# Encoder block on eight cores: q and k over three banks, squares of the decay on ScalarE, near key tiles spread over a chunk, copied sums, and another order of the first loads

**Profile.** One profiled execution on the slowest core, in us unless ns is written; L12 is line 12 of the kernel. 1 busy time (PEld: TensorE's weight loads), 2 busy tenths in 40 slices (PEclk: granted clock), 3 DMA queues, 4 the chain that ended last, 5 costly groups with the idle time before them and its releaser, 6 DMA issues.

```text
span 5133.3 us, 68392 instructions; the slowest of 8 cores (5099.3 to 5133.3 us)
## 1 busy us (share of the span) xinstructions
PE 4003.6 (78%) x26388; PEld 2080.0 (41%) x26388; DVE 1831.1 (36%) x2636; ACT 2159.6 (42%) x2653; POOL 820.6 (16%) x658
## 2 busy tenths in 40 slices
PE   4777599996967477749999786830599899899998
PEld 2333255554423243325555532310244444444444
DVE  4776433332122467753323212259511111111111
ACT  4666488886121366648888712110011111111111
POOL 1333100000302033320000030200121211211211
PEclk9989799998978699879999997955799999999999
DMA  5322100002734422210000083551299999999997
GB/s 103 50 48 48 47 15 29 29 15 30 80 88 74 122 46 50 46 55 15 29 15 29 12 82 92 70 126 30 53 164 172 168 170 172 169 171 170 168 172 122
DMA packets 374877, 429.51 MB, mean 84 GB/s; under 512 B 230688, under 2 KB 232992, under 8 KB 374560
## 3 DMA queue, kind: packets, MB, share of 16 engines
q0 software_dynamic: 338416, 311.49, 42.5%
q1 hardware_dynamic: 36144, 113.64, 6.3%
HBM read 602.26 MB, written 83.95 MB: 134 GB/s over the span
## 4 chain that ended last, share of the span: by engine, by line
PE 66%; DVE 13%; ACT 9%; issue 7%; DMA 2%; another core or an unknown queue 1%; POOL 1%; SPq 0%; DVEq 0%; ACTq 0%; POOLq 0%
PE pb L322 20%; PE psp L322 18%; PE pb L1182 9%; PE pb L749 9%; PE psp L729 5%; ACT E_u L786 3%; PE psp L737 2%; DVE idxu_u L1218 1%; DVE vals_u L1216 1%; DVE work_u L1221 1%; PE psp L430 1%; ACT rsb_u L491 1%; PE psp L738 1%; ACT rsb_u L494 1%
## 5 line engine op out<-in xcount | busy, mean ns | idle before, releaser
L786 ACT ACTIVATE E_u<-psp,far_t_u 128x1024 bf16<-128x1024 f32 x1024 | 1073.0, 1131 | 212.2 <-PE psp L738 154.0
L749 PE MATMUL pb<-Vh_u,E_u 128*128 128x129 bf16 x8192 | 647.6, 228 | 28.7 <-DVE dif_u L826 28.7
L749 PEld LDWEIGHTS pb<-Vh_u,E_u 128*128 128x128 bf16 x8192 | 513.6, 101 | 193.2 <-issue 175.1
L322 PE MATMUL psp<-xgT_u,gu_u 128*128 128x512 bf16 x2048 | 485.2, 391 | 69.2 <-DMA gu_u<-w_up_e 68.2
L729 PE MATMUL psp<-qT_u,kT_u 64*128 64x512 bf16 x2048 | 409.0, 391 | 134.9 <-DVE strip_lo_u L807 58.8
L322 PE MATMUL pb<-xgT_u,gu_u 128*128 128x512 bf16 x2048 | 467.0, 381 | 0.0
L1182 PE MATMUL pb<-dn_u,hgT_u 128*128 128x512 bf16 x2048 | 453.3, 381 | 3.5 <-DVE hgT_u L1251 3.5
L322 PEld LDWEIGHTS psp<-xgT_u,gu_u 128*128 128x128 bf16 x2048 | 203.6, 100 | 325.9 <-issue 96.4
L322 PEld LDWEIGHTS pb<-xgT_u,gu_u 128*128 128x128 bf16 x2048 | 202.1, 99 | 247.7 <-issue 10.8
L1182 PEld LDWEIGHTS pb<-dn_u,hgT_u 128*128 128x128 bf16 x2048 | 199.2, 98 | 239.1 <-issue 10.4
L1196 ACT ACTIVATE silu_u<-pb 128x512 f32<-128x512 f32 x128 | 76.4, 597 | 456.6 <-PE pb L322 456.6
(11 more groups left out here) (173 smaller groups left out, 5732.2 us busy)
## 6 DMA issues: line engine op xcount, KB each, us to landing
gu_u<-w_gate_e POOLq DMA_DIRECT2D x64, 1024.0 KB, 37.1
gu_u<-w_up_e POOLq DMA_DIRECT2D x64, 1024.0 KB, 48.6
dn_u<-w_down_e POOLq DMA_DIRECT2D x64, 1024.0 KB, 34.1
xb_u<-x SPq DMA_DIRECT2D x32, 512.0 KB, 4.5
xres_u<-x SPq DMA_DIRECT2D x32, 512.0 KB, 3.9
wpc_u<-w_in POOLq DMA_DIRECT2D x64, 256.0 KB, 5.3
out<-hbuf_u SPq DMA_DIRECT2D x32, 512.0 KB, 2.6
v_scr<-vst_u SPq DMA_DIRECT2D x16, 516.0 KB, 2.7
```

The lines of the kernel that those rows point to most:

```text
L322: ins = P.e.matmul(bank, l, r, start=(i == 0), stop=(i == n - 1))
L749: ins = P.e.matmul(o_reg(m, t), Eb[u % NEB][:, m * 512 + t * 128:m * 512 + (t + 1) * 128], Vh[h % 2][:, kc, :], start=(kc == 0 and i % 3 = ...
L786: A.e.activation(out=Eb[u % NEB][:], in_=spair[u % 2][:], func=AF.Exp, bias=far_t[:, col:col + 1]).then_inc(ACc.sem, ACc.up(("exp", s, u)))
```

**Timings so far.**

| | us |
|---|---|
| median of 3 runs | 5128.66 |
| the runs | 5125.77 to 5512.57 |
| the profiled execution | 5134.89 |
| its span on the slowest core (1) | 5133.3 |

**Reference program.**

```python
xn = rmsnorm(h, g_mix)
proj = xn @ w_in                      # (B, 2048, 7168): q, k, v, x_lru, y_lru, two gates
q, k = rmsnorm(q, g_q), rmsnorm(k, g_k)          # over 64 columns
p = softmax(q k^T * 64**-0.5 + rel_bias[bucket(key - query)])    # 8 heads x 2 maps
o = (p[0] - lam * p[1]) @ v           # 128 columns a head
branch_a = rmsnorm(o, g_subln) * (1 - lam_init) @ w_proj_attn

xc = conv(x_lru, width 4) + conv_b
# for the forward and the backward direction:
r, i = sigmoid(xc @ w_r + b_r), sigmoid(xc @ w_i + b_i)
a = exp(-8 * r * softplus(-lambda))
h_dir = scan(a, sqrt(1 - a * a) * i * xc)        # h[t] = a[t] h[t-1] + ...
branch_r = (h_fwd + h_bwd) * gelu(y_lru) @ w_proj_lru

h = h + (sigmoid(gate_a) * branch_a + sigmoid(gate_r) * branch_r) @ w_out
hn = rmsnorm(h, g_ffn)
h = h + experts(hn)                   # 16 experts, each takes the 256 best tokens of a sequence
```

**Patch.**

- The pieces of q and k go over banks 4, 5 and 6; the sums of squares use bank 7 alone.
- The x projection of the next channel is cut in two halves that come after the first two pieces of q, and its copies are cut likewise.
- The squares of the decay are taken by ScalarE, no longer by GpSimd.
- In attention the key tiles of a chunk come in another order: near tiles at places 2, 4, 6 and so on, far tiles between them.
- The product of a tile with v always comes one step after its exp; before, the first four of a chunk came late, together.
- The sums in banks 4 to 6 are copied to `ob`, bank by bank, and the next chunk waits for a bank's copy and not for the combined result.
- There are 8 exp buffers and no longer 6.
- The constants are loaded by ScalarE's queue, the loads of x on SyncE's queue do not wait for them, and the arithmetic on them comes just ahead of the first lru stage.

```diff
@@ -162,13 +162,13 @@
         ln_half = sb(es, "ln_half", [128, 1], F32)
 
 
-        def sp_const():
-            for o, i in ((gmix_b[:], g_mix_d.partition_broadcast(128)), (gffn_b[:], g_ffn_d.partition_broadcast(128)),
-                         (gq2[:], g_q_d), (gk2[:], g_k_d), (gsub_b[:], g_subln_d.rearrange("a b -> (a b)").partition_broadcast(128)),
+        def act_const_ld():
+            A.e.dma_start(out=gmix_b[:], in_=g_mix_d.partition_broadcast(128)).then_inc(c_gm.sem, c_gm.up("all", 16))
+            for o, i in ((gffn_b[:], g_ffn_d.partition_broadcast(128)), (gq2[:], g_q_d), (gk2[:], g_k_d), (gsub_b[:], g_subln_d.rearrange("a b -> (a b)").partition_broadcast(128)),
                          (lam_t[:], lam_d.rearrange("a d -> (a d)").partition_broadcast(128)),
                          (far_t[:], far_d), (convw[:], conv_w_d), (convb[:], conv_b_d), (gbias[:], gate_b_d),
                          (nlogc[:], lru_lambda_d)):
-                Y.e.dma_start(out=o, in_=i).then_inc(c_sp.sem, c_sp.up("all", 16))
+                A.e.dma_start(out=o, in_=i).then_inc(c_sp.sem, c_sp.up("all", 16))
 
         def pool_const():
...
@@ -187,6 +187,8 @@
             V.e.memset(blk_bf[64:128, 64:128], 1.0).then_inc(DVc.sem, DVc.up("blk"))
             V.wait_ge(POc, "ident")
             V.e.tensor_copy(out=ident_bf[:], in_=ident_f[:]).then_inc(DVc.sem, DVc.up("ident"))
+
+        def dve_const():
             V.wait_ge(c_sp, "all")
...
@@ -369,12 +371,6 @@
             G.wait_ge(PEc, ("y", s, 0, 1))
             load(wy, d_wy, 4096, 1)
             for c in range(8):
-                for dr in range(2):
-                    if c > 0:
-                        G.wait_ge(DVc, ("lru", s, c - 1))
-                    G.wait_ge(ACc, ("a", s, c, dr))
-                    G.e.tensor_tensor(out=tb[dr][:], in0=ra[dr][:], in1=ra[dr][:], op=ALU.mult).then_inc(
-                        POc.sem, POc.up(("a2", s, c, dr)))
                 if c + 1 < 8:
                     G.wait_ge(PEc, ("v", s, c, 3))
...
@@ -402,14 +398,13 @@
                     Y.e.dma_start(out=scr, in_=st[:]).then_inc(d.sem, d.up((s, c), 16))
 
         def pe_lru(s):
-            def x_proj(c):
+            def x_proj(c, hf):
                 P.wait_ge(d_wx, (s, c))
-                for hf in range(2):
-                    if c > 0:
-                        P.wait_ge(ACc, ("th", s, c - 1, 1, 1, hf))
-                    for i in range(2):
-                        ins = mm8(spair[hf][:, chunk(i)], [(wx[:, dc, :], xnT[:, dc, chunk(2 * hf + i)]) for dc in range(8)])
-                    ins.then_inc(PEc.sem, PEc.up(("x", s, c, hf)))
+                if c > 0:
+                    P.wait_ge(ACc, ("th", s, c - 1, 1, 1, hf))
+                for i in range(2):
+                    ins = mm8(spair[hf][:, chunk(i)], [(wx[:, dc, :], xnT[:, dc, chunk(2 * hf + i)]) for dc in range(8)])
+                ins.then_inc(PEc.sem, PEc.up(("x", s, c, hf)))
 
             def y_proj(c, tc):
                 hf = tc // 2
...
@@ -446,56 +441,72 @@
             def qk_proj(h, j):
                 w, d = (wq, d_wq) if j < 4 else (wk, d_wk)
                 P.wait_ge(d, (s, h))
-                if j >= 2:
-                    P.wait_ge(DVc, ("qk", s, h, j - 2))
-                else:
+                if j >= 3:
+                    P.wait_ge(DVc, ("qk", s, h, j - 3))
+                elif j < 2:
                     P.wait_ge(DVc, ("vcp", s, h, 2 + j))
-                mm8(banks[4 + j % 2], [(w[:, dc, :], xnT[:, dc, chunk(j % 4)]) for dc in range(8)]).then_inc(
+                elif h > 0:
+                    P.wait_ge(DVc, ("qk", s, h - 1, 5))
+                mm8(banks[4 + j % 3], [(w[:, dc, :], xnT[:, dc, chunk(j % 4)]) for dc in range(8)]).then_inc(
                     PEc.sem, PEc.up(("qkp", s, h, j)))
 
             def qk_sums(h, j):
                 P.wait_ge(ACc, ("sq", s, h, j))
-                if j >= 2 or h > 0:
-                    P.wait_ge(ACc, ("rs", s, h, j - 2) if j >= 2 else ("rs", s, h - 1, 6 + j))
-                P.e.matmul(banks[6 + j % 2], blk_bf[:], sqb[j % 2][:], start=True, stop=True).then_inc(
+                if j > 0 or h > 0:
+                    P.wait_ge(ACc, ("ln", s, h, j - 1) if j > 0 else ("ln", s, h - 1, 7))
+                P.e.matmul(banks[7], blk_bf[:], sqb[j % 2][:], start=True, stop=True).then_inc(
                     PEc.sem, PEc.up(("blk", s, h, j)))
 
-            x_proj(0)
+            x_proj(0, 0)
+            x_proj(0, 1)
             for tc in range(4):
                 y_proj(0, tc)
             for c in range(8):
                 for i, (dr, gate) in enumerate(((0, 0), (0, 1), (1, 0), (1, 1))):
                     gates(c, dr, gate)
                     v_proj(c, i)
-                if c + 1 < 8:
-                    x_proj(c + 1)
+                more = c + 1 < 8
                 qk_proj(c, 0)
-                for j in range(8):
-                    if j + 1 < 8:
-                        qk_proj(c, j + 1)
-                    qk_sums(c, j)
-                    if 2 <= j < 6 and c + 1 < 8:
-                        y_proj(c + 1, j - 2)
+                qk_proj(c, 1)
+                if more:
+                    x_proj(c + 1, 0)
+                qk_sums(c, 0)
+                qk_proj(c, 2)
+                qk_sums(c, 1)
+                if more:
+                    x_proj(c + 1, 1)
+                for j in range(3, 8):
+                    qk_proj(c, j)
+                    qk_sums(c, j - 1)
+                    if j < 7 and more:
+                        y_proj(c + 1, j - 3)
+                qk_sums(c, 7)
 
         def act_lru(s):
             def qk_square(h, j):
                 A.wait_ge(PEc, ("qkp", s, h, j))
                 if j >= 2:
                     A.wait_ge(PEc, ("blk", s, h, j - 2))
-                A.e.activation(out=sqb[j % 2][:], in_=banks[4 + j % 2], func=AF.Square).then_inc(ACc.sem, ACc.up(("sq", s, h, j)))
+                A.e.activation(out=sqb[j % 2][:], in_=banks[4 + j % 3], func=AF.Square).then_inc(ACc.sem, ACc.up(("sq", s, h, j)))
 
             def qk_rsqrt(h, j):
                 A.wait_ge(PEc, ("blk", s, h, j))
                 if j >= 2 or h > 0:
                     A.wait_ge(DVc, ("qk", s, h, j - 2) if j >= 2 else ("qk", s, h - 1, 6 + j))
-                A.e.activation(out=rsb[j % 2][:], in_=banks[6 + j % 2], func=AF.Ln, bias=eps64[:, 0:1]).then_inc(
+                A.e.activation(out=rsb[j % 2][:], in_=banks[7], func=AF.Ln, bias=eps64[:, 0:1]).then_inc(
                     ACc.sem, ACc.up(("ln", s, h, j)))
                 A.wait_ge(ACc, ("ln", s, h, j))
                 A.e.activation(out=rsb[j % 2][:], in_=rsb[j % 2][:], func=AF.Exp, scale=-0.5).then_inc(
                     ACc.sem, ACc.up(("rs", s, h, j)))
 
+            def decay_square(c, dr):
+                A.wait_ge(ACc, ("a", s, c, dr))
+                if c > 0:
+                    A.wait_ge(DVc, ("lru", s, c - 1))
+                A.e.activation(out=tb[dr][:], in_=ra[dr][:], func=AF.Square).then_inc(ACc.sem, ACc.up(("a2", s, c, dr)))
+
             def root_ln(c, dr):
-                A.wait_ge(POc, ("a2", s, c, dr))
+                A.wait_ge(ACc, ("a2", s, c, dr))
                 A.e.activation(out=tb[dr][:], in_=tb[dr][:], func=AF.Ln, scale=-1.0, bias=one_c[:, 0:1]).then_inc(
                     ACc.sem, ACc.up(("l", s, c, dr)))
 
@@ -525,27 +536,32 @@
                     A.e.activation(out=ra[dr][:], in_=ra[dr][:], func=AF.Exp, scale=nlogc[:, dr, c:c + 1],
                                    bias=nlogc[:, dr, c:c + 1]).then_inc(ACc.sem, ACc.up(("a", s, c, dr)))
                 qk_square(c, 0)
-                for j in range(8):
+                qk_square(c, 1)
+                decay_square(c, 0)
+                qk_rsqrt(c, 0)
+                root_ln(c, 0)
+                qk_square(c, 2)
+                qk_rsqrt(c, 1)
+                root_exp(c, 0)
+                qk_square(c, 3)
+                qk_rsqrt(c, 2)
+                decay_square(c, 1)
+                root_ln(c, 1)
+                qk_square(c, 4)
+                qk_rsqrt(c, 3)
+                root_exp(c, 1)
+                for j in range(4, 8):
                     if j + 1 < 8:
                         qk_square(c, j + 1)
                     qk_rsqrt(c, j)
-                    if j == 0:
-                        root_ln(c, 0)
-                    elif j == 1:
-                        root_exp(c, 0)
-                    elif j == 2:
-                        root_ln(c, 1)
-                    elif j == 3:
-                        root_exp(c, 1)
 
         def dve_lru(s):
-            def x_copy(c):
-                for hf in range(2):
-                    V.wait_ge(PEc, ("x", s, c, hf))
-                    if c > 0:
-                        V.wait_ge(DVc, ("conv", s, c - 1, 3))
-                    V.e.tensor_copy(out=xpad[:, 2 + hf * 1024:2 + (hf + 1) * 1024], in_=spair[hf][:]).then_inc(
-                        DVc.sem, DVc.up(("xpad", s, c, hf)))
```

(98 more changed lines are left out.)

**Forecast.** The prediction took waits for scalings to bound the recurrent stage and ScalarE's pace to set attention's far tiles. It summed 5129 - 142 (recurrent) - 77 (attention) - 12 (start) to about 4900 us, 8 in 10 between 4850 and 4980.

**Effect.** Run time went down by 4.7%.

| | before | after |
|---|---|---|
| median of 3 runs, us | 5128.66 | 4882.94 |
| the runs, us | 5125.77 to 5512.57 | 4878.12 to 4899.38 |
| span of the profiled execution, slowest core, us | 5133.3 | 4897.6 |

The ratio is 0.9531 with a 95% interval of 0.9479 to 0.9583; the prediction was 4900 us, in a range of 4850 to 4980.

A forecast was written before the change was run, and what follows sets the result against it.

The forecast's parts named there:

- The mechanism: Recurrent stage: with two banks every q and k projection waits for a scaling behind long VectorE work, then TensorE runs half-clocked.
- that term: Recurrent stage: removing most waits and the slow phase brings a channel to about 51.5 us, 9.5 less; 15 channels give 142.
- The step on GpSimd: Recurrent stage: without GpSimd's squares the gate products take some 4.7 us, not 7.89; ScalarE gets two squares of about 2 us.
- Attention: Attention stages: 64 chunks at 1.2 us saved give 77 us, from the chunk turn; spreading near tiles brings almost nothing.
- the price of the turn from one chunk of queries to the next: Attention: the 1.75 us wait at a chunk's turn goes, as copies release banks earlier, and about 0.5 us stays.
- the reason why spreading should bring almost nothing: Attention: with still two pairs of score banks, a near tile holds ScalarE up by 0.4 to 0.5 us as before.
- The start: Kernel start: ScalarE issues the constants, so the first square starts near 19 us, not 31.26; 3 us returns, about 12 saved.

**Why the time came out as forecast, and which of its steps did not.**

The main cause is the third bank for q and k. With that bank alone added to the kernel before, it took 4956.92 us (ratio 0.9657), and the recurrent stage of the second sequence 444.9 us instead of 534.3. With the whole change except that bank, it took 5123.13 us (0.9978), and the stage 552.9 us. So of the 101 us that this stage gained the bank alone gives 89, and without it the rest of the change, in which moving the squares of the decay to ScalarE costs 30 us as long as there are two banks, gives the stage nothing. The recurrent stages of both sequences gave 207 of the 243 us.

The mechanism was forecast rightly and undersized. The prediction had it that each projection waits for a scaling two pieces back, which is queued behind long VectorE work, and that TensorE runs at half its clock after such waits. The profile bears this out. Over the first recurrent stage TensorE waited 87.1 us for these scalings before and 4.7 us after. Eight matmuls after a wait took 3.57 us at a granted clock of 0.50, the 1.2 GHz level, against 1.89 us at 2.4 GHz. The granted clock over about four channels rose from 0.89 to 0.95. Of the 13 us that a channel gained, about 10 are those waits (48.5 us in five channels), and about 3.5 are TensorE's own work, which took 45.7 us a channel before and 42.3 us after. The Trainium skill, page "PSUM — Partial Sum Buffer", section "The four PSUM rules", says that one matmul output takes at most one bank, 512 columns of fp32. A piece of q here is 512 columns, so banks count the pieces that can be under way; this case's runs show what two and three are worth.

The size was off in that term: 9.5 us a channel over 15 channels, 142 us, was the forecast, and (539.6 - 433.9) / 8 = 13.2 us and (534.3 - 432.9) / 8 = 12.7 us over all 16 were measured. The forecast had a channel at 51.5 us, and it took 48.1. Which wait of the forecast was too long is not known.

The step on GpSimd failed. The prediction counted the squares' move to ScalarE among the gains, as the gate products ran in 7.89 us beside GpSimd and would take some 4.7 alone. They do take 4.49 us alone, but the stage does not profit. The kernel before with only this move became 1.3% slower (ratio 1.0134), its recurrent stage going from 534.3 to 564.5 us; and the changed kernel with the move undone had a stage of 427.8 us instead of 432.9. ScalarE's 1.90 us a square lie ahead of the root that the scaling waits for, in the chain; GpSimd's 10.71 us a channel did not lie in it. How much of the 30 us is the place in which the experiment put the squares was not tried. The Trainium skill, page "GPSIMD Engine Reference", section "Specifications", says that GpSimd shares its interfaces to SBUF with VectorE, which contend when a VectorE instruction has two inputs in SBUF. The trace agrees: the gate products, with two such inputs, take 7.89 us beside GpSimd and 4.49 without.

The order of the engines (q ahead of x, x in halves) is worth about 17 us a sequence, if one compares the third bank alone with the changed kernel whose squares are back on GpSimd: 444.9 and 427.8 us. With the bank's 89 us and 5 us lost to the squares that makes the 101.

Attention was oversized: 77 us forecast, 45 measured. Two steps failed there. The first is the price of the turn from one chunk of queries to the next. The prediction took one turn, 1.75 us of waiting, for all 64, and 0.5 us for what would stay. At that turn TensorE's granted clock had dropped to 0.50; over all turns before ScalarE waited 1.03 us, 0.71 where the clock was full. After the change it waited 1.21 us, so the turn became no cheaper. The copies came as forecast, three in 1.36 us, but the tile in place 4 of the new chunk was near, with four more matmuls, and its scores came behind the first product, which waits for the copies.

The second is the reason why spreading should bring almost nothing, that a near tile would hold ScalarE up as before. The waits in the rest of a chunk, nearly all for near tiles, were 1.23 us with the tiles in natural order and 0.64 spread, while the wait at the turn went from 0.64 to 1.21 us. The two cancel, so that attention took 606.4 us a sequence with the changed kernel's key tiles back in natural order and 603.4 spread, and the step was right in its number by luck. With the near tiles from place 3 and not from place 2, attention took 590.7 us, and the kernel 4849.20 us (ratio 0.9444). So about 19 of the 22 us that a sequence gained come from what else changed there, the copies with the earlier products and the two added exp buffers, which were not tried apart.

The start was oversized too: 12 us forecast, 6 measured. The first square came 20 us earlier and not 12, as ScalarE had issued its loads by 10 us, where SyncE had taken until 18.7. But then ScalarE waited 11.84 us for the fifth load of x, which now runs beside the weights of the gates (27.0 us to landing) and the constants. That these loads slow it is read from the trace and was not tried.

The errors went opposite ways: 65 us too little in the recurrent stage, 32 and 6 us too much in the other two, and 15 us that came back in stages that the change does not touch and for which nothing was forecast. Of these 15, 7 are in the experts' stage, where the profiles of all these kernels, alike there, range from 1462 to 1492 us. That 4900 stood so near 4883 is in good part luck.

**What to carry to other kernels.**

Where a piece goes round three engines and a bank is held the whole way, count the pieces in flight before looking at busy shares: one more bank was worth 17% of the stage, with no instruction removed. Contention that a profile shows is worth removing only if the slowed operation has a waiter. Moving work from an idle engine to one in the chain can cost its full duration: the squares, 3.8 us a channel, cost 30 us of a stage of eight channels with two banks and 5 us with three. A cost read at one boundary should be read at the next ones too before it is multiplied, with the granted clock beside it. And a change that brings nothing can be a gain and a loss that cancel: look at where the waits moved before giving it up.

**What the runs showed of the hardware that was not expected.**

Nothing new in kind. In size: in the changed kernel with two banks for q and k, the eight matmuls behind a wait of 3.42 us took 3.57 us instead of 1.89 (granted clock 0.50), and sixteen more 4.48 instead of 3.62, so this wait cost TensorE's queue about 2.5 us more than its own length. In attention before the change, the 179 of 496 turns ahead of which the granted clock had dropped cost ScalarE 1.60 us of waiting, and the others 0.71. A load of 512 KB of x took 4.5 us by the page of before (median of 32) and 13.5 us (median of eight) beside the loads of the gate weights and the constants.
